# x's first two tiles in one transfer, the first weight unit whole, token tiles and halo two units earlier in the queue

**Profiler page.** One profiled execution on the slowest core, in us unless ns is written; L12 is line 12 of the kernel. 1 busy time (PEld: TensorE's weight loads), 2 busy tenths in 40 slices (PEclk: granted clock), 3 DMA queues, 4 the chain that ended last, 5 costly groups with the idle time before them and its releaser, 6 DMA issues.

```text
span 140.3 us, 2345 instructions; the slowest of 8 cores (138.3 to 140.4 us)
## 1 busy us (share of the span) xinstructions
PE 131.7 (94%) x786; PEld 112.4 (80%) x786; DVE 115.2 (82%) x265; ACT 98.1 (70%) x212; POOL 42.0 (30%) x39
## 2 busy tenths in 40 slices
PE   5859969999999899999999999999999899999992
PEld 6738648888887798987877899899988688888881
DVE  0336978767999999987979989999999988799653
ACT  4456286948997686989799899579994889462200
POOL 2000000005844744160020572956204083610000
PEclk9999999999999999999999999999999999999999
DMA  4899999999999844440493266450314443100034
GB/s 102 193 325 282 305 348 329 313 280 355 364 346 322 245 165 155 149 149 5 149 242 116 93 183 193 183 195 0 95 60 149 149 140 107 51 5 0 0 125 174
DMA packets 8586, 25.06 MB, mean 179 GB/s; under 512 B 1216, under 2 KB 1984, under 8 KB 8576
## 3 DMA queue, kind: packets, MB, share of 16 engines
q1 hardware_dynamic: 8576, 24.93, 55.5%
HBM read 23.87 MB, written 1.05 MB: 178 GB/s over the span
## 4 chain that ended last, share of the span: by engine, by line
PE 52%; DVE 19%; DMA 15%; SPq 5%; issue 4%; ACT 3%; DVEq 0%; ACTq 0%
PE acc L1156 17%; PE acc L1138 11%; DMA u_norm<-in_halo 8%; PE acc L1123 8%; DMA raw<-in_w 7%; DVE w_split L708 6%; PE turn L1011 5%; PE sc L995 4%; PE acc L1182 3%; SPq L450 2%; PE turn L1022 2%; DVE mq L918 1%; PE turn L1032 1%; DVE x_tok L973 1%; ACT w_split L548 1%
## 5 line engine op out<-in xcount | busy, mean ns | idle before, releaser
L708 DVE TENSOR_TENSOR w_split<-raw,w_split 128x1024 fp32r<-128x1024 f32 x34 | 42.9, 1268 | 6.4 <-ACT w_split L548 6.4
L548 ACT ACTIVATE w_split<-raw 128x1024 fp32r<-128x1024 f32 x35 | 36.6, 1053 | 8.3 <-DMA raw<-in_w 8.2
L1156 PE MATMUL acc<-xn,w_split 128*128 128x256 f32 x240 | 33.4, 288 | 0.0
L1156 PEld LDWEIGHTS acc<-xn,w_split 128*128 128x128 f32 x240 | 30.5, 191 | 1.2
L519 POOL TENSOR_TENSOR p_score<-p_score,rinv 128x512 f32<-128x512 f32 x12 | 18.3, 1531 | 35.9 <-DVE rinv L804 35.8
L1111 PE MATMUL acc<-w_split,xn 128*128 128x512 f32 x96 | 24.5, 399 | 3.5 <-ACT w_split L612 1.6
L1138 PE MATMUL acc<-w_split,y_split 128*128 128x512 f32 x96 | 24.5, 397 | 0.0
L1111 PEld LDWEIGHTS acc<-w_split,xn 128*128 128x128 f32 x96 | 17.1, 188 | 8.4 <-ACT w_split L612 2.0
L1138 PEld LDWEIGHTS acc<-w_split,y_split 128*128 128x128 f32 x96 | 17.3, 188 | 3.2
L603 ACT ACTIVATE p_score<-p_score,nmax 128x129 f32<-128x129 f32 (+1 forms) x40 | 16.4, 414 | 1.4 <-DVE nmax L775 1.4
L509 POOL TENSOR_TENSOR ur<-uvar,half 128x8 f32<-128x8 f32 (+1 forms) x8 | 12.8, 1604 | 7.8 <-DVE uvar L861 7.8
(11 more groups left out here) (108 smaller groups left out, 194.3 us busy)
## 6 DMA issues: line engine op xcount, KB each, us to landing
raw<-in_w SPq DMA_DIRECT2D x35, 512.0 KB, 4.9
x_tok<-in_x SPq DMA_DIRECT2D x2, 512.0 KB, 11.7
y<-in_memT SPq DMA_DIRECT2D x4, 256.0 KB, 12.5
gate<-in_mem SPq DMA_DIRECT2D x2, 512.0 KB, 9.1
gate<-in_xT SPq DMA_DIRECT2D x3, 320.0 KB, 9.5
out<-x_tok SPq DMA_DIRECT2D x3, 256.0 KB, 2.4
raw<-in_w SPq DMA_DIRECT2D x2, 256.0 KB, 4.6
u_norm<-in_halo SPq DMA_DIRECT2D x1, 256.0 KB, 11.8
```

The source lines that it names most:

```text
L548: act.activation(ws[:, j % W_RING, 0, :], raw[:, j % RAW_RING, :], ACT.Copy).then_inc(w_hi, 1)
L708: dve.tensor_tensor(ws[:, j % W_RING, 1, :], raw[:, j % RAW_RING, :], ws[:, j % W_RING, 0, :].bitcast(F32), ALU.subtract).then_inc(w_lo, 1)
L1156: last = pe.matmul(bank[:, j * TOK:(j + 1) * TOK], weights(n, b, slice(first_col + j * P, first_col + (j + 1) * P)), x_part(k, a, slice(0, ...
```

**Starting point.**

| | before |
|---|---|
| time, median of 3 runs | 143.17 us |
| the profiled execution's own time | 142.8 us |
| its span, first to last instruction | 140.3 us (138.3 to 140.4 over the 8 cores) |
| TensorE matmul busy | 131.7 us (94%) |
| VectorE busy | 115.2 us (82%) |
| ScalarE busy | 98.1 us (70%) |
| GpSimd busy | 42.0 us (30%) |
| read from HBM / written | 23.87 MB / 1.05 MB |
| granted TensorE clock | 1.000 on seven cores, 0.997 on core 7 |

**Task.**

```python
D_MODEL, SEQ, CHUNK, HEAD_DIM, N_HEADS, A_KV_HEADS, N_MEM, MEM_HEADS = 1024, 2048, 64, 64, 16, 2, 256, 4

def rms_norm(x, g):
    return x * lax.rsqrt(jnp.mean(x * x, axis=-1, keepdims=True) + EPS) * g

def reference(x, mem, norm_g, ...):          # DEPTH is 1: only the sliding-window layer
    mk, mv = jnp.split(rms_norm(mem, mem_norm_g) @ mem_w_kv, 2, axis=-1)
    mk = rms_norm(mk.reshape(B, -1, MEM_HEADS, HEAD_DIM), mem_k_norm_g)
    u = rms_norm(x, norm_g[0]) @ a_w_in[0]
    u_mix, u_memq, u_gate = jnp.split(u, [1280, 1280 + 256], axis=-1)
    # chunks of 64 queries see their own chunk of keys and the one before, ALiBi, a learned sink per head,
    # RMS norm of each query and key head; 16 query heads share 2 key/value heads
    y_mix = sliding_window_sink_attention(u_mix, a_q_norm_g[0], a_k_norm_g[0], a_sink[0])
    y_mem = memory_cross_attention(u_memq, mem_q_norm_g[0], mk, mv)
    y = jnp.concatenate([y_mix, y_mem], axis=-1) * jax.nn.silu(u_gate)
    return x + y @ w_out[0]
```

**Change tried.** The first two tiles of x come in one transfer, into the columns after the gains (`gx_x0`, where the keys are put later). The first unit comes in one transfer instead of two halves, with a semaphore of the ring instead of two of its own. The constants are asked for behind the last tiles of x and the fourth unit. Both token tiles and the halo stand two units earlier in the queue. The slot tables of all engines are set anew around this; the diff shows the lines of the head among them.

```diff
-X_LOADS = ((0,), (1,), (2, 3), (4, 5), (6, 7))
+X_LOADS = ((0, 1), (2, 3), (4, 5), (6, 7))
...
-HI_AT = {1: 1, 3: 2, 5: 3, 7: 4, 8: 5, 9: 6, 10: 7, 13: 8, 15: 9, 17: 10, 19: 11, 20: 12, 21: 13, 24: 14, 25: 15, 29: 16,
...
+HI_AT = {2: 1, 4: 2, 6: 3, 8: 4, 9: 5, 10: 6, 12: 7, 13: 8, 14: 9, 15: 10, 17: 11, 18: 12, 20: 13, 22: 14, 24: 15,
...
-X_STATS_AT = {12: 0, 14: 1, 15: 2}
+X_STATS_AT = {9: 0, 11: 1, 12: 2}
-SQUARE_AT = {10: (KV, 0), 11: (KV, 1), 16: (Q0, 0), 17: (Q0, 1), 21: (Q1, 0), 22: (Q1, 1), 42: (MEM, 0), 45: (MEM, 1)}
+SQUARE_AT = {9: (KV, 0), 10: (KV, 1), 14: (Q0, 0), 16: (Q0, 1), 21: (Q1, 0), 22: (Q1, 1), 37: (MEM, 0), 40: (MEM, 1)}
-X_HI_AT = {0: 0, 1: 1, 2: 2, 3: 3, 4: 4, 5: 5, 6: 6, 7: 7}
-FIRST_HI_AT = {0: 0, 1: 1}
+X_HI_AT = {0: 0, 1: 1, 3: 2, 4: 3, 5: 4, 6: 5, 7: 6, 8: 7}
+FIRST_HI_AT = {1: 0, 2: 1}
-HALO_SQUARE_AT, VALUES_AT, HALO_VALUES_AT, MEM_VALUES_AT = 13, 15, 20, 50
-ACT_SLOTS = 72
+HALO_SQUARE_AT, VALUES_AT, HALO_VALUES_AT, MEM_VALUES_AT = 14, 13, 15, 43
+ACT_SLOTS = 63
...
-LO_AT = {2: 1, 3: 2, 6: 3, 8: 4, 9: 5, 10: 6, 11: 7, 14: 8, 16: 9, 18: 10, 20: 11, 21: 12, 27: 14, 29: 15, 33: 16,
...
+LO_AT = {2: 1, 3: 2, 6: 3, 8: 4, 9: 5, 11: 6, 13: 7, 15: 8, 16: 9, 17: 10, 19: 11, 21: 12, 26: 14, 28: 15, 35: 16,
...
-FIRST_LO_AT = {0: 0, 1: 1}
-BIAS_AT = {6: 2, 12: 1, 21: 0}
-X_VAR_AT, HALO_X_VAR_AT, MEM_X_VAR_AT, HALO_SUM_AT = 14, 16, 42, 12
+FIRST_LO_AT = {1: 0, 2: 1}
+BIAS_AT = {8: 2, 10: 1, 11: 0}
+X_VAR_AT, HALO_X_VAR_AT, MEM_X_VAR_AT, HALO_SUM_AT = 12, 13, 41, 14
...
-DVE_SLOTS = 78
+DVE_SLOTS = 82
...
         def x_land(k, cols):
 
-            return gx_x0[:, 2 * KT + cols.start:2 * KT + cols.stop] if k == 0 else x_raw[:, k, cols]
+            if k >= len(X_LOADS[0]):
+                return x_raw[:, k, cols]
+            first = 2 * KT + k * (TOK + HALO)
+            return gx_x0[:, first + cols.start:first + cols.stop]
...
         def wait_raw(eng, j):
 
-            eng.wait_ge(raw_full[j % RAW_RING], 16 * (j // RAW_RING + (j % RAW_RING > 0)))
+            eng.wait_ge(raw_full[j % RAW_RING], 16 * (j // RAW_RING + 1))
...
-            def load_half(i):
-                cols = slice(i * 512, (i + 1) * 512)
-                sp.dma_start(raw[:, 0, cols], w[ORDER[0], :, cols]).then_inc(first_full[i], 16)
-
...
             load_x(0)
-            load_half(0)
+            load_unit(0)
+            load_unit(1)
             load_x(1)
-            load_half(1)
-            load_unit(1)
+            load_unit(2)
             load_x(2)
-            load_unit(2)
+            load_unit(3)
             load_x(3)
             for dst, src in ((slope_dist[:], alibi), (ident[:], ident_d), (gn[:], gains), (snk[:], sink)):
                 sp.dma_start(dst, src).then_inc(const_full, 16)
-            load_unit(3)
-            load_x(4)
             load_unit(4)
             load_unit(5)
+            sp.dma_start(x_tok[:, 0, :], x_d[0:P, :]).then_inc(tok_full[0], 16)
             load_unit(6)
+            sp.dma_start(x_tok[:, 1, :], x_d[P:2 * P, :]).then_inc(tok_full[1], 16)
             load_unit(7)
-            sp.dma_start(x_tok[:, 0, :], x_d[0:P, :]).then_inc(tok_full[0], 16)
+            sp.dma_start(un[64:128].rearrange("p a b -> p (a b)"), halo_d).then_inc(tok_full[2], 16)
             load_unit(8)
-            sp.dma_start(x_tok[:, 1, :], x_d[P:2 * P, :]).then_inc(tok_full[1], 16)
             load_unit(9)
-            sp.dma_start(un[64:128].rearrange("p a b -> p (a b)"), halo_d).then_inc(tok_full[2], 16)
...
                 if q in FIRST_HI_AT:
                     half_unit = FIRST_HI_AT[q]
                     cols = slice(half_unit * 512, (half_unit + 1) * 512)
-                    act.wait_ge(first_full[half_unit], 16)
+                    wait_raw(act, 0)
                     act.activation(ws[:, 0, 0, cols], raw[:, 0, cols], ACT.Copy).then_inc(w_hi, 1)
```

More of the change, by code:

```diff
@@ L65 @@
 PV_UNITS = [u for u in range(N_UNITS) if u < WIN_UNITS or (u - WIN_UNITS) % TILES == TILES - 1]
[L68 to L74, removed]
@@ L76 @@
-Y_HALF_AT = {42: 0, 44: 1, 47: 2, 50: 3, 53: 4, 58: 5, 62: 6, 64: 7, 68: 9, 70: 11}
-P_HI_AT = {33: 0, 34: 1, 41: 2, 46: 3, 49: 4, 52: 5, 54: 6, 62: 7, 64: 8, 65: 9, 67: 10, 68: 11}
-EXP_AT = {26: 0, 30: 1, 35: 2, 40: 3, 43: 4, 45: 5, 51: 6, 54: 7, 61: 8, 63: 9, 64: 10, 66: 11}
-HI_AT = {1: 1, 3: 2, 5: 3, 7: 4, 8: 5, 9: 6, 10: 7, 13: 8, 15: 9, 17: 10, 19: 11, 20: 12, 21: 13, 24: 14, 25: 15, 29: 16,
-         31: 17, 32: 18, 34: 19, 38: 20, 39: 21, 44: 22, 45: 23, 46: 24, 47: 25, 48: 26, 53: 27, 56: 28, 57: 29, 60: 30,
-         63: 31, 64: 32, 65: 33, 66: 34, 71: 35}
@@ L82 @@
-X_STATS_AT = {12: 0, 14: 1, 15: 2}
-MEM_STATS_AT = {33: 3, 37: 4}
-MEM_HI_AT = {17: 0, 18: 1, 20: 2, 23: 3, 26: 4, 27: 5, 28: 6, 30: 7}
-SQUARE_AT = {10: (KV, 0), 11: (KV, 1), 16: (Q0, 0), 17: (Q0, 1), 21: (Q1, 0), 22: (Q1, 1), 42: (MEM, 0), 45: (MEM, 1)}
[L86 to L90, removed]
-X_HI_AT = {0: 0, 1: 1, 2: 2, 3: 3, 4: 4, 5: 5, 6: 6, 7: 7}
@@ L101 @@
-LO_AT = {2: 1, 3: 2, 6: 3, 8: 4, 9: 5, 10: 6, 11: 7, 14: 8, 16: 9, 18: 10, 20: 11, 21: 12, 27: 14, 29: 15, 33: 16,
[L102 to L112, removed]
-FIRST_LO_AT = {0: 0, 1: 1}
-BIAS_AT = {6: 2, 12: 1, 21: 0}
-X_VAR_AT, HALO_X_VAR_AT, MEM_X_VAR_AT, HALO_SUM_AT = 14, 16, 42, 12
-HALO_VARIANCE_AT, HALO_NORM_AT, V_EVEN_AT, HALO_KEYS_AT = 16, 21, 36, 23
@@ L117 @@
-R_DIAG_AT, RBC_AT, LAST_PROD_AT = 26, 34, 75
-DVE_SLOTS = 78
+QK_AT = {55: 0, 58: 1, 61: 2, 69: 3, 75: 4, 78: 5, 83: 6, 88: 7, 104: 8, 106: 9, 112: 10, 113: 11}
+T_AT = {65: 0, 69: 1, 76: 2, 83: 3, 88: 4, 94: 5, 98: 6, 105: 7, 114: 8, 116: 9, 119: 10, 123: 11}
+PV_AT = {74: 0, 82: 1, 84: 2, 92: 3, 96: 4, 103: 5, 104: 6, 113: 7, 120: 9, 126: 11}
+KEYS_AT = {34: 0, 45: 1}
+Q_AT = {50: (0, 0), 52: (0, 1), 71: (1, 0), 73: (1, 1)}
+MK_AT = {99: 0, 101: 1}
+HALO_AT, R_AT = 49, 58
+Y_HALF_AT = {35: 0, 39: 1, 42: 2, 45: 3, 47: 4, 50: 5, 51: 6, 54: 7, 61: 9, 62: 11}
@@ new lines @@
+P_HI_AT = {30: 0, 31: 1, 36: 2, 40: 3, 44: 4, 46: 5, 48: 6, 53: 7, 55: 8, 56: 9, 58: 10, 61: 11}
+EXP_AT = {27: 0, 28: 1, 30: 2, 35: 3, 38: 4, 41: 5, 44: 6, 47: 7, 52: 8, 53: 9, 54: 10, 57: 11}
+HI_AT = {2: 1, 4: 2, 6: 3, 8: 4, 9: 5, 10: 6, 12: 7, 13: 8, 14: 9, 15: 10, 17: 11, 18: 12, 20: 13, 22: 14, 24: 15,
+         26: 16, 27: 17, 28: 18, 29: 19, 31: 20, 32: 21, 34: 22, 36: 23, 39: 24, 42: 25, 43: 26, 45: 27, 48: 28, 50: 29,
+         52: 30, 53: 31, 55: 32, 59: 33, 60: 34, 61: 35}
+X_STATS_AT = {9: 0, 11: 1, 12: 2}
@@ new lines @@
+MEM_STATS_AT = {25: 3, 28: 4}
+MEM_HI_AT = {15: 0, 17: 1, 18: 2, 19: 3, 22: 4, 23: 5, 25: 6, 26: 7}
+SQUARE_AT = {9: (KV, 0), 10: (KV, 1), 14: (Q0, 0), 16: (Q0, 1), 21: (Q1, 0), 22: (Q1, 1), 37: (MEM, 0), 40: (MEM, 1)}
+KEYS_HI_AT = {17: 0, 20: 1}
+Q_EVAC_AT = {22: (0, 0), 24: (0, 1), 32: (1, 0), 33: (1, 1)}
+MK_HI_AT = {48: 0, 49: 1}
+TANH_AT = {32: 0, 36: 1, 51: 2, 53: 3, 58: 4}
+Y_HI_AT = {49: 0, 51: 1, 56: 2, 61: 3, 62: 4}
+X_HI_AT = {0: 0, 1: 1, 3: 2, 4: 3, 5: 4, 6: 5, 7: 6, 8: 7}
+FIRST_HI_AT = {1: 0, 2: 1}
@@ new lines @@
+HALO_SQUARE_AT, VALUES_AT, HALO_VALUES_AT, MEM_VALUES_AT = 14, 13, 15, 43
+ACT_SLOTS = 63
+Z_AT = {38: 0, 39: 1, 60: 2, 64: 3, 66: 4}
+SCORE_AT = {29: 0, 33: 1, 36: 2, 41: 3, 45: 4, 47: 5, 51: 6, 58: 7, 65: 8, 68: 9, 70: 10, 72: 11}
+Y_ADD_AT = {47: 0, 50: 1, 54: 2, 56: 3, 59: 4, 64: 5, 66: 6, 71: 7, 77: 9, 79: 11}
+P_LO_AT = {39: 0, 41: 1, 46: 2, 51: 3, 55: 4, 58: 5, 61: 6, 69: 7, 72: 8, 73: 9, 75: 10, 77: 11}
+RECIP_AT = {33: 0, 37: 1, 40: 2, 45: 3, 49: 4, 53: 5, 57: 6, 63: 7, 68: 8, 70: 9, 71: 10, 74: 11}
@@ new lines @@
+LO_AT = {2: 1, 3: 2, 6: 3, 8: 4, 9: 5, 11: 6, 13: 7, 15: 8, 16: 9, 17: 10, 19: 11, 21: 12, 26: 14, 28: 15, 35: 16,
+         36: 17, 39: 18, 42: 19, 43: 20, 44: 21, 48: 22, 51: 23, 52: 24, 53: 25, 55: 26, 61: 27, 67: 28, 70: 29, 73: 30,
+         76: 31, 77: 32, 79: 33, 80: 34, 81: 35}
+MEM_LO_AT = {19: 0, 29: 1, 30: 2, 31: 3, 32: 4, 33: 5, 34: 6, 43: 7}
+SUMS_AT = {11: (KV, 0), 12: (KV, 1), 16: (Q0, 0), 18: (Q0, 1), 22: (Q1, 0), 25: (Q1, 1), 47: (MEM, 0), 54: (MEM, 1)}
+VARIANCE_AT = {12: (KV, 0), 13: (KV, 1), 17: (Q0, 0), 19: (Q0, 1), 24: (Q1, 0), 27: (Q1, 1), 48: (MEM, 0), 56: (MEM, 1)}
@@ new lines @@
+NORM_AT = {15: (KV, 0), 19: (KV, 1), 21: (Q0, 0), 23: (Q0, 1), 28: (Q1, 0), 31: (Q1, 1), 56: (MEM, 0), 60: (MEM, 1)}
+KEYS_LO_AT = {19: 0, 21: 1}
+MK_LO_AT = {61: 0, 62: 1}
+SILU_AT = {45: 0, 47: 1, 68: 2, 75: 3, 78: 4}
+Y_LO_AT = {63: 0, 66: 1, 74: 2, 77: 3, 80: 4}
+X_LO_AT = {0: 0, 1: 1, 3: 2, 4: 3, 5: 4, 6: 5, 7: 6, 8: 7}
+FIRST_LO_AT = {1: 0, 2: 1}
+BIAS_AT = {8: 2, 10: 1, 11: 0}
+X_VAR_AT, HALO_X_VAR_AT, MEM_X_VAR_AT, HALO_SUM_AT = 12, 13, 41, 14
+HALO_VARIANCE_AT, HALO_NORM_AT, V_EVEN_AT, HALO_KEYS_AT = 16, 20, 26, 22
@@ L120 @@
+R_DIAG_AT, RBC_AT, LAST_PROD_AT = 15, 35, 79
+DVE_SLOTS = 82
 POWER_AT = {0: (KV, 0), 1: (KV, 1), 2: (Q0, 0), 3: (Q0, 1), 4: (Q1, 0), 5: (Q1, 1), 10: (MEM, 0), 11: (MEM, 1)}
-P_NORM_AT = {5: 0, 6: 1, 7: 2, 8: 3, 9: 4, 10: 5, 12: 6, 13: 7, 14: 8, 15: 9, 16: 10, 17: 11}
```

(4 more changed lines are left out.)

**Forecast.** The prediction took transfers to set the pace at the kernel's head. Its terms, 1.2 + 0.4 - 0.4 = 1.2 us gained of 143.17, led to 142.0 us, range 140.2 to 144.0.

**Effect.** Change in run time: +2.0%.

| | before | after |
|---|---|---|
| time | 143.24 us, median of 4 runs (143.11 to 144.14) | 146.28 us, median of 4 runs (144.83 to 146.56) |
| ratio | | 1.0195, 95% interval 1.0137 to 1.0252: slower, clear of noise; the interval reaches to both sides of 2% |
| the profiled execution's own time | 142.8 us | 146.22 us |
| its span on the slowest core | 140.3 us | 143.9 us |
| spans over the 8 cores | 138.3 to 140.4 us | 138.8 to 143.9 us |

One of the four runs after, 146.56 us, had the cores of one die slower than the other's and is left out of the ratio, which is therefore not the quotient of the two medians.

What follows compares the result with a forecast made beforehand.

Steps and rivals of the forecast that it cites:

- 0.4 us of general allowance: From unit 6 to the eighth unit: new waits from tokens moved ahead and ScalarE's earlier KV squares, 0.4 us taken off.
- The 840 KB: Kernel head: first two x tiles and first unit, in two longer-row transfers instead of four, land about 6.0, not 7.84.
- The two steps: TensorE's first two steps at the head: 3.24 us instead of 5.93, ending at 9.9 instead of 11.1, 1.2 us gained.
- the sum: Whole kernel: 1.2 us from the head, plus 0.4, minus 0.4 of new waits, gives 1.2 us of 143.17.
- The constants behind the last x transfer: Head: constants asked for later should take away a small wait for the fourth unit, about 0.4 us.
- Earlier token tiles: Tokens and halo two units earlier: VectorE and KV epilogue go ahead, little of TensorE freed, up to 1 MB before eighth unit.
- VectorE starts its work earlier by as much: From 40 us on VectorE is nearly full; starting earlier by as much, it should carry the 1.2 us gain to the end.
- The strongest way to the other side: First transfers no faster, TensorE starting near 8 us, reordered slots and tokens making it wait at Q0's end and Q1: 144.2 us.

**Why the prediction missed.**

The forecast was 142.0 us, a gain of 1.2, and the kernel takes 146.28, a loss of 1.95%. (Below, a unit is 512 KB of weights, whose high part ScalarE makes and whose low part VectorE or, for unit 13 alone, GpSimd makes by a subtraction. KV, Q0 and Q1 are the first three slices of weights, G0 the gate slice that follows Q1 and begins with units 12 and 13, MEM the slice after it.)

**The main cause of the measured time: GpSimd and VectorE meet in one place.** In the kernel before, VectorE makes the low part of unit 12 at about 43.7 us (median of the cores) and GpSimd starts that of unit 13 between 44.3 and 46.5 us, after it. The change brings unit 13 to ScalarE 2 us earlier (42.5 instead of 44.6 us), and moves GpSimd's subtraction onto VectorE's. It now starts as soon as GpSimd's previous instruction, a power for the RMS norm, is done, and both that power and VectorE's row of work up to unit 12 set out from the same instruction, the scaling of the second KV tile. Their ways are about 1.75 us long on either side, so on six of eight cores GpSimd is ahead by the same 0.02 us. VectorE's subtraction then takes 3.45 to 3.47 us instead of 1.23; TensorE waits 1.4 us for it and 0.8 us for VectorE's next work; Q1's start to G0's is 13.3 to 13.5 us, where the two cores without the meeting have 11.9 to 12.0 (the kernel before has 11.9 to 13.3, 12.3 in the median); and on three cores the granted clock falls to 0.50, which is 1.2 GHz, behind those waits, and G0 to MEM takes 1.3 us more than on the three other cores with the meeting. The Trainium skill, SBUF — State Buffer, has VectorE and GpSimd share a pair of ports, and says under "Who interferes with whom" that a VectorE instruction with two SBUF inputs contends with a GpSimd instruction that reads SBUF. The trace agrees: both subtractions have two SBUF inputs, and VectorE's ends 1.08 us after GpSimd's, nearly its own length of 1.23. With one wait that has GpSimd begin after VectorE, the changed kernel takes 142.97 us where the kernel before takes 142.81 (ratio 1.0015, 0.9985 to 1.0046), and the long subtraction, the wait and the late fall of the clock are gone on all cores. With twice the warm-ups in both, the same one wait moves the ratio from 1.0235 to 0.9974. The prediction never asked where GpSimd's big instructions would fall; it took new waits as 0.4 us of general allowance, and that is the step that failed most: the one wait that keeps the two apart is worth 1.8 to 2.5% of the time, some 3 us.

**"The 840 KB land at 6.0 us rather than 7.84; TensorE starts at 6.6."** They came at about 6.7 us (median), where the second half had come at 7.6, so two transfers with longer rows instead of four gained 0.9 us and not 1.8 (no run separates the longer rows from the smaller number), and TensorE started at 6.8 to 8.1 us. The direction was right, its size was off by half, and the start of the first product, which had only needed 424 KB, went from 5.3 to 7.4 us in the median.

**"The two steps then run through in 3.24 us."** They took 5.8 us on the slowest core, 7.71 to 13.50. After 1.6 to 2.9 us without work, TensorE ran its first products 0.43 us apart on seven cores, the pace of 1.2 GHz, and after it 0.235, that of 2.4 GHz. At the end the price of this was nothing, though: in the changed kernel, warm-ups up to 7 us put all of them at full pace, Q1 started at 34.1 us in the median against 34.0 without them, and the kernel still took 145.98 us. Six warm-ups fewer in the kernel before made 6 or more products slow on seven cores and Q1 1.0 us later, and yet MEM started no later and the ratio was 0.9982 (0.9953 to 1.0011). The step was wrong and did not cause the miss. It also shows that the sum counted microseconds at the head as microseconds of the time, which they weren't: behind Q1 a delay of 1 us is made up.

**"The constants behind the last x transfer take away a wait for the fourth unit: 0.4 us."** The unit did come earlier, to ScalarE at 14.5 us instead of 16.3 in the median. None of it is left at Q1, which starts 1.4 us later than before.

**"Earlier token tiles free little, and put up to 1 MB ahead of the eighth unit: 0.4 us of new waits."** The mechanism was named, and its size at Q1 taken far too small. ScalarE starts unit 6 at 25.9 us instead of 21.8, unit 7 at 29.0 instead of 24.2 and unit 8 at 31.4 instead of 28.8, and Q1, which needs unit 8's low part, starts at 34.0 us instead of 32.6 in the median. For unit 6 the transfer is not the last wait: ScalarE first squares KV sums, as the prediction had noted, and waits for TensorE to finish them (1.90 us on the slowest core, 0.2 to 2.8 us on the eight). At the end little or nothing of this is left: with GpSimd's wait put in, Q1 still starts at 33.5 us, but MEM at 61.3 where the kernel before has 61.4. With the tables of the kernel before, the earlier tokens alone cost 1.2% (0.8 to 1.6) and the new head alone 0.7% (0.4 to 1.1), both measured on another chip with a lower granted clock. With the new tables and GpSimd's wait put in, all of the change together is level with the kernel before, so the new tables win it back. Which slots win it was not tried; two of VectorE's subtractions that take 2.06 us each in the kernel before, beside GpSimd's work near 88 and 106 us, take 1.23 us or less in the kernel after.

**"VectorE starts its work earlier by as much, so the gain reaches the end."** There was no gain to carry: the head gave nothing at Q1's start. The strongest way to the other side was named for the right stretch of the queue, but its 144.2 us came from waits at Q0's last units and Q1, and the loss that reached the end came at G0.

**What to carry to other kernels.**

When a change moves transfers, follow not only TensorE's waits but each large instruction of GpSimd, and see whether a VectorE instruction with two SBUF inputs now starts in its time; where it is ahead by 0.02 us, a subtraction of 1.23 us becomes 3.46 us, and here a wait that orders the two cost nothing. Cores that run one program and differ by 5 us are an experiment already made: compare stage by stage the ones that have the event with those that don't. And where the DMA is full, a tile moved forward is a unit moved back; look at which of the two something waits for.

**What the runs showed of the hardware.**

- The order of two starts 0.02 us apart decided 2.2 us: GpSimd's 2.39 us ran undisturbed, VectorE's was held up for all of it. Where VectorE was first it was the other way round: on one core of the kernel with twice the warm-ups it began at 43.54 us and took 1.22, and GpSimd, from 44.17 us on, took 2.86. In GpSimd's time in the kernel where it waits, VectorE ran instructions with an input in PSUM, and they took their usual 0.69 and 0.49 us.
- TensorE's clock fell to 0.50 on three of six cores after waits of 1.40 and 0.75 us with 1 us of work between them, and on five of six in the kernel with twice the warm-ups. It fell to it near 50 us on none where VectorE's subtraction was short.
- After warm-ups that ended at 5.2 us and 1.6 to 2.9 us of standing still, the first products ran at the pace of 1.2 GHz, on five cores until 12.5 to 13.4 us; on core 0, after 2.0 us of it, they ran at full pace. The pause alone doesn't make it: in the kernel before, five cores started at 4.9 to 5.3 us, right behind the warm-ups, and their first 2 to 5 products ran at the slow pace too. The Trainium skill, TensorE: Matmul & The Clock Gate, Part 1: The HAM clock gate, lets the array start at 1.2 GHz and rise with sustained work; the trace agrees, with 0.43 us from product to product early and 0.235 later. The rows of the slowest core show a granted clock of 1.00 in this stretch all the same, so there it has to be read off the pace of the products; on core 5 the column shows it (window, length, TensorE busy, clock, DMA share, GB/s):

```profile
8.00:11.00 3.00, 3.00 (x10) 0.50 1.00 283
12.00:15.00 3.00, 3.00 (x15) 1.00 0.97 293
```

- Two chips differed: one took 142.8 us for the kernel before, the other 145.0. On the second the kernel with the new head alone shows a granted clock of 0.81 in the middle of the products of Q0 (window, length, TensorE busy, clock, DMA share, GB/s, core 4):

```profile
20.00:30.00 10.00, 9.87 (x42) 0.81 1.01 309
```
